# One core, a two-layer streaming encoder step: which engine divides the attention powers, and the order of two VectorE lists

**Profile.** The page is one execution under the profiler, slowest core; times in us unless marked ns, Lnnn a source line. Parts: engine busy times, 40 slices in busy tenths (PEclk is TensorE's granted clock), DMA queues, the critical chain, the costliest instruction groups (busy, mean ns, idle before and its releaser), DMA issues.

```text
span 2695.9 us, 40972 instructions
## 1 busy us (share of the span) xinstructions
PE 2640.4 (98%) x17188; PEld 2579.6 (96%) x17188; DVE 1433.8 (53%) x2358; ACT 622.9 (23%) x1316; POOL 933.4 (35%) x435
## 2 busy tenths in 40 slices
PE   8998999999999999999999999999999999999997
PEld 7886899999999999999999977999999999999997
DVE  7966555444444444667773058654444444444566
ACT  4548331000000000224132157331000000000043
POOL 3311234333333344333433310224443433333430
PEclk9999999999999999999999999999999999999999
DMA  4101211111111111113133232311111111111111
GB/s 146 50 17 64 80 47 48 48 40 47 43 44 47 48 48 47 48 48 129 47 90 102 95 102 90 136 40 48 47 48 47 40 48 40 47 48 48 55 40 65
DMA packets 65488, 162.49 MB, mean 60 GB/s; under 512 B 7696, under 2 KB 36368, under 8 KB 64408
## 3 DMA queue, kind: packets, MB, share of 16 engines
q1 hardware_dynamic: 35312, 115.17, 13.7%
q10 hardware_dynamic: 29992, 44.70, 4.9%
HBM read 139.43 MB, written 20.42 MB: 59 GB/s over the span
## 4 chain that ended last, share of the span: by engine, by line
PE 91%; DVE 4%; ACT 3%; issue 1%; ACTq 0%; DVEq 0%
PE ps L456 29%; PE ps L458 29%; PE ps L457 29%; PE ps L978 1%; DVE uc L1299 1%; PE ps L684 0%; ACT ss L1931 0%; PE ps L702 0%; PE ps L908 0%; PE ps L668 0%; ACT ck L2115 0%; DVE lr L1322 0%; PE ps L563 0%; ACT L2143 0%; ACT L2165 0%
## 5 line engine op out<-in xcount | busy, mean ns | idle before, releaser
L456 PE MATMUL ps<-xh,wh 128*128 128x352 f32 x3432 | 1117.0, 325 | 19.2 <-DVE xl L1014 12.2
L457 PE MATMUL ps<-xl,wh 128*128 128x352 f32 x3432 | 1110.3, 324 | 0.0
L458 PE MATMUL ps<-xh,wl 128*128 128x352 f32 x3432 | 1110.3, 324 | 0.0
L540 POOL TENSOR_TENSOR wh<-raw,seeds 128x1024 fp32r<-128x1024 f32 x195 | 398.8, 2045 | 1377.7 <-PE ps L458 1343.5
L456 PEld LDWEIGHTS ps<-xh,wh 128*128 128x128 f32 x3432 | 648.2, 189 | 27.0 <-issue 19.1
L457 PEld LDWEIGHTS ps<-xl,wh 128*128 128x128 f32 x3432 | 648.3, 189 | 1.7
L458 PEld LDWEIGHTS ps<-xh,wl 128*128 128x128 f32 x3432 | 648.2, 189 | 0.0
L542 POOL TENSOR_TENSOR wl<-raw,wh 128x1024 fp32r<-128x1024 f32 x208 | 525.1, 2525 | 206.3 <-ACT wh L1714 127.8
L1129 DVE TENSOR_TENSOR tmpa<-ps,rstd 128x352 f32<-128x352 f32 x132 | 69.1, 524 | 720.1 <-PE ps L458 711.2
L456 PE MATMUL ps<-hh,wh 128*128 128x352 f32 x1056 | 340.4, 322 | 0.0
L458 PE MATMUL ps<-hh,wl 128*128 128x352 f32 x1056 | 340.0, 322 | 0.0
(11 more groups left out here) (267 smaller groups left out, 2325.9 us busy)
## 6 DMA issues: line engine op xcount, KB each, us to landing
raw<-wstream SPq DMA_DIRECT2D x208, 512.0 KB, 3.6
vod<-stage ACTq DMA_DIRECT2D x72, 128.0 KB, 1.9
vb<-vod ACTq DMA_DIRECT2D x9, 512.0 KB, 4.0
ob<-vod ACTq DMA_DIRECT2D x9, 512.0 KB, 3.8
x<-xT ACTq DMA_DIRECT2D x2, 2112.0 KB, 8.2
xsave<-x ACTq DMA_DIRECT2D x1, 4224.0 KB, 13.1
x<-xsave ACTq DMA_DIRECT2D x1, 4224.0 KB, 13.4
yT<-ybuf SPq DMA_DIRECT2D x6, 704.0 KB, 3.3
```

Source lines behind the costliest of these rows:

```text
L456: pe.matmul(out, whi, mhi, start=first, stop=False)
L457: pe.matmul(out, whi, mlo, start=False, stop=False)
L458: return pe.matmul(out, wlo, mhi, start=False, stop=last)
L540: pool.tensor_tensor(hi, raw[:, r, :], zero, ALU.add).then_inc(hi_made, 1)
```

**Timings so far.**

- Time, median of 3 runs: 2697.84 us (2696.9 to 2699.97)
- The profiled execution: its own time, and its span: 2697.7 us, 2695.9 us
- TensorE busy (matmul): 2640.4 us, 98%
- VectorE / ScalarE / GpSimd busy: 1433.8 / 622.9 / 933.4 us
- Chain that ended last: TensorE 91%, VectorE 4%, ScalarE 3%

**Reference program.**

```python
def _attend(q, k, v, bias, sinks):            # layer 0
    s = jnp.einsum('...qkgd,...skd->...kgqs', q, k) * (B_HEAD_DIM ** -0.5) + bias
    sink = jnp.broadcast_to(sinks[:, :, None, None], s.shape[:-1] + (1,))
    p = jax.nn.softmax(jnp.concatenate([s, sink], axis=-1), axis=-1)[..., :-1]
    return jnp.einsum('...kgqs,...skd->...qkgd', p, v)

def _mlstm_chunk(carry, xs):                  # layer 1
    ...
    num = jnp.einsum('nthd,..', s, v) + w_prev * jnp.einsum('..', q, c_m)
    den = s.sum(axis=-1) + w_prev * jnp.einsum('nthd,nhd->nht', q, n_m)
    norm = jnp.maximum(jnp.abs(den), jnp.exp(-m_t))
    h = num / norm.transpose(0, 2, 1)[..., None]
    ...
    c_new = decay[..., None, None] * c_m + jnp.einsum('nhs,nshd,nshe->nhde', ws, k, v)
    n_new = decay[..., None] * n_m + jnp.einsum('nhs,nshd->nhd', ws, k)
```

**Modification.** Four things move. The powers of both halves of the first four query blocks (`h` 0 to 7) are divided by VectorE; from block 4 on ScalarE divides the odd halves as before. The high parts of weight blocks 14 to 17 (the first four of the output projection) are made by GpSimd instead of ScalarE. In query blocks 1, 2, 5 (and 7, where nothing stands between) VectorE empties the fill's accumulator after it has biased the next half ("distances") instead of before. In each chunk of layer 1 the eight updates of the memory stand ahead of the denominators in VectorE's list instead of behind them.

```diff
--- before.py
+++ after.py
@@ -214,7 +214,7 @@
         high_made = sem("high_made")
 
 
-        ACT_HIGH = [1, 2, 3] + [B0_OUT + j for j in range(4)] + [b for b0 in (B0_FFN, B1_GATE, B1_FFN) for b in (b0, b0 + 1)]
+        ACT_HIGH = [1, 2, 3] + [b for b0 in (B0_FFN, B1_GATE, B1_FFN) for b in (b0, b0 + 1)]
         zero_ready = sem("zero_ready")
         block_done = sem("block_done")
         acc_done = sem("acc_done")
@@ -389,8 +389,10 @@
 
         FILL_A = {0: 4, 1: 6, 2: 7, 4: 9, 5: 11, 6: 12, 7: 14}
         FILL_B = {0: 5, 3: 8, 4: 10, 6: 13, 8: 15}
-
-        HIGH_AT = {1: (B0_OUT, B0_OUT + 1), 2: (B0_OUT + 2,), 3: (B0_OUT + 3,)}
+        def act_divides(h):
+
+            return h % 2 == 1 and h >= 8
+
 
         FILL_BANK = (7, 6, 5, 4) + 12 * (7,)
 
@@ -672,7 +674,10 @@
 
             def transpose_p(h):
                 w = q_cols(h // 2)[1]
-                pe.wait_ge(p_ready[h % 2], h // 2 + 1)
+                if act_divides(h):
+                    pe.wait_ge(p_ready[1], h // 2 - 4 + 1)
+                else:
+                    pe.wait_ge(p_ready[0], h + 1 - max(0, h // 2 - 4))
                 if h == 0:
 
                     pe.wait_ge(fill_free, 4)
@@ -1381,7 +1386,7 @@
                 r = [sm[0:w, h % 4, j, :] for j in range(6)]
                 dve.wait_ge(exp_done, h + 1)
                 step(dve.tensor_tensor(r[4], r[4], r[3], ALU.add))
-                if h % 2 == 1:
+                if act_divides(h):
                     dve.reciprocal(r[5], r[4]).then_inc(sums_ready, 1)
                     return
                 step(dve.reciprocal(r[5], r[4]))
@@ -1454,10 +1459,14 @@
                     maxima(2 * n + 4)
                 if n + 1 < NQ:
                     shares(2 * n + 3)
-                filled(FILL_A.get(n))
+
+                if n in FILL_B:
+                    filled(FILL_A.get(n))
                 if n + 2 < NQ:
                     biased(2 * n + 5)
                     maxima(2 * n + 5)
+                if n not in FILL_B:
+                    filled(FILL_A.get(n))
                 if n < NT:
                     y_low(n)
                 if n == 3:
@@ -1628,15 +1637,13 @@
                     for h in range(1, H):
                         normalise(h)
                 numerator(3)
+                for u in range(8):
+                    update(n, u)
                 dve.wait_ge(num_read, 1 + 4 * n + 4)
                 step(dve.scalar_tensor_tensor(st[:, 32:36], iq[:, :, HC], -1.0, iq[:, :, HC], ALU.mult, ALU.max))
                 step(dve.tensor_tensor(st[:, 32:36], st[:, 32:36],
                                        cols[:, ds(TAKEN[n], 1), 2, :].rearrange("p a h -> p (a h)"), ALU.max))
                 step(dve.reciprocal(st[:, 36:40], st[:, 32:36]))
-                for u in range(4):
-                    update(n, u)
-                for u in range(4, 8):
-                    update(n, u)
                 if nxt is not None and last is not None:
                     out_low(last)
                 dve.wait_ge(o_in, 16 * (n + 1))
@@ -1935,7 +1942,7 @@
             def divide(h):
 
                 w = q_cols(h // 2)[1]
-                act.wait_ge(sums_ready, h // 2 + 1)
+                act.wait_ge(sums_ready, h // 2 - 4 + 1)
                 act.wait_ge(exp_done, h + 1)
                 for g in range(4):
                     sg = ss[h % 4][0:w, g, :]
@@ -1969,7 +1976,6 @@
 
             exps(0)
             exps(1)
-            divide(1)
             for n in range(NQ):
                 copy_p(2 * n)
                 copy_p(2 * n + 1)
@@ -1985,10 +1991,8 @@
                     act.wait_ge(s_done, 2 * NQ)
                     act.wait_ge(mix_low, LOW_O012)
                     act.dma_start(x[:, 4:8, :], I["xT"][:, 4:8, :]).then_inc(x_in, 16)
-                if n + 1 < NQ:
+                if n + 1 < NQ and act_divides(2 * n + 3):
                     divide(2 * n + 3)
-                for b in HIGH_AT.get(n, ()):
-                    weight_high(b)
                 if n + 2 < NQ:
                     exps(2 * n + 4)
                 if n < NT:
```

**Effect.** The edit hardly moved the run time (+0.18%).

The changed kernel took 2702.74 us (median of 18 runs, 2698.81 to 2705.42) against 2697.81 us of the kernel before (18 runs, 2694.95 to 2699.97): ratio 1.0018, 95% interval 1.0012 to 1.0025. It is slower by 4.9 us where a gain of 8 us was forecast. The profiled execution took 2702.43 us with a span of 2700.6 us.

What follows compares the result with a forecast made beforehand. TensorE, 98% busy, was taken to bound the kernel, so only its idle time could be won. Attention's net -5 us and the memory's -3 us summed to -8 us, giving 2690 us, range 2684 to 2696.

Steps and rivals of the forecast that it cites:

- The gain in attention: Attention: 6 us won by relieving ScalarE, 1 us lost again in block 0, net about -5 us.
- the high parts at no price: Attention: four high parts of 1.04 us, 4.2 us, leave ScalarE; the sum charged nothing for GpSimd making them.
- ScalarE sets the pace from 217 to 244 us, so taking 12 us of work from it wins 6 us.: Attention: ScalarE busy 24.3 of 27 us; removing divisions (7.9 us) and high parts (4.2 us) wins 6 us.
- Emptying the fill later frees the maxima.: Attention: maxima stood behind TensorE's fill in the chain of waits; freeing them counted within the 6 us won.
- the way to a slower kernel: Attention: GpSimd's high parts block VectorE, 8 us, plus divisions, 5 us, giving 2701 us; slower by over 0.2% had chance 0.06.
- One extra division ahead of the emptying of fill 4 loses 1 us.: Attention, block 0: the extra division delays an emptying for which TensorE already waits 1.7 us; 1 us lost.
- The added divisions make VectorE the new pace and cost 5 us.: Attention: four divisions moved to VectorE, with GpSimd's blocks, make it the pace; 5 us in the slower case, chance 0.06.
- Updates ahead of the denominators win 3 us in the memory.: Memory's chunks: updates start before denominators of about 1.4 us; of 4.0 us of TensorE waits about 3 go.
- The slack of 2.5 us: Memory's chunks: later denominators have slack because VectorE waits about 2.5 us per chunk for the decay powers.

Runs made afterwards that it cites:

- the two new orders alone: Kernel before with only fills emptied behind the maxima in blocks 1, 2, 5 and memory updates ahead of denominators; 2696.89 us, ratio 0.9996.

**Why the prediction was wrong.**

**The main cause.** The change gave GpSimd the high parts of four weight blocks, and GpSimd's work then held VectorE in attention's first four query blocks. With these four parts alone put back on ScalarE the kernel took 2695.53 us, 0.9986 of the kernel before (0.9977 to 0.9995), where the whole change took 1.0018 (1.0012 to 1.0025): the move of four instructions costs 8.6 us, give or take 3, more than the whole loss of 4.9. With the odd divisions on ScalarE as well, the same move costs 7.3 us, give or take 3.5 (1.0023 against 0.9996). In the traces attention is 7.1 us shorter with them back (92.5 us from the first copy of transposes to the last full-width one, against 99.6).

**How.** GpSimd started on weight block 14 at the moment fill 4 ended, at 198.23 us; in the kernel before, where ScalarE made the high part, GpSimd's work on that block began at 214.50 us. VectorE's next sum of two four-column operands took 2.31 us instead of 0.15 and ended 0.01 us after GpSimd's low part of the block; the emptying of fill 4 behind it came at 204.58 us instead of 200.67; TensorE's gap grew from 1.7 to 5.3 us; and fill 5 then ran mostly at 1.2 GHz and took 6.7 us instead of 4.0. Gap and clock together explain the 5.0 us by which block 0 is longer than with the parts on ScalarE (2.3 + 2.7). Three of the four long holds in these blocks (the sum of 2.31 us, a division of 3.26 and a rounding of 3.30) lie beside low parts, which GpSimd made before as well: the move does not only add four instructions, it also sets when the others run. With only the emptying of fill 4 moved ahead of that sum the kernel took 2698.61 us, 1.0002 of the kernel before: 4.3 of the 8.6 us, give or take 3. The rest is, as that kernel's trace reads, the same hold on other VectorE instructions in blocks 0 to 3 (a rounding of 3.78 us instead of 1.62) and the clock falls; no run takes it apart. Letting GpSimd start only after each emptying mended block 0 whole but made blocks 1 to 3 5.8 us longer than with the parts on ScalarE (41.5 against 35.7), and the kernel took 2701.19 us, 1.0009 (1.0000 to 1.0018).

The Trainium skill, in "SBUF — State Buffer", section "SBUF: two separate sides", says that VectorE and GpSimd share one pair of ports as "an exclusive lock, not a bandwidth split", which a VectorE instruction with two SBUF inputs needs, and that the one that starts first holds it for its whole instruction. The traces agree: the sum (both inputs in SBUF) went from 0.15 to 2.31 us, the division from 1.22 to 3.26, while the emptying of a fill, with one input in PSUM, took 0.58 us at 222.90 us in the middle of a GpSimd instruction that ran from 222.84 to 225.21.

**Step by step.** The gain in attention and the high parts at no price are the steps that failed and decide the outcome.

- *ScalarE sets the pace from 217 to 244 us, so taking 12 us of work from it wins 6 us.* This step failed. Of the 12 us only 3.8 lay in that stretch of the kernel before (one division of 1.7 us and two high parts of 1.05); the rest lay ahead of it. The four divisions were also 6.8 us and not 7.9, since the four instructions of one overlap (1.7 us, not 4 x 0.496). In the changed kernel VectorE was the busiest engine there, 23.7 us of 27, part of it in holds. Even with the high parts back on ScalarE and the divisions still moved, attention is only 1.2 us shorter than before (92.5 against 93.7). Idle time of TensorE (7.5 us there) was taken as if one engine's relief would fill it; in that run the relief handed a part of the wait on: TensorE waited 5.7 us for the copies of the transposes instead of 8.4, but 3.0 us for the emptying of fill 4 instead of 1.7.
- *Emptying the fill later frees the maxima.* Not borne out. With the two new orders alone attention took 94.9 us against 93.7, and its trace has a clock fall at 234 to 242 us that the kernel before has not; the mean granted clock was 0.994 to 0.995 in all eleven runs of it, against 0.995 to 0.997 in the runs of the kernel before.
- *Four high parts of 1.04 us leave ScalarE at no price in the sum.* This is the step that turned the sign. On GpSimd they took 2.30 us each, beside four low parts of 2.4, and VectorE's two-input instructions paid: in these blocks their excess over unheld length grew from 2.1 us (one instruction in the kernel before) to 7.3 us (3.5 in the sums, 2.0 in the divisions, 1.8 in the roundings). The prediction named this as the way to a slower kernel and put 13 us on it, 8 for the holds and 5 for the divisions (from 2690 us that makes 2703, not the 2701 it gave). The cause was right. Its 8 us come near the 8.6 measured for the move, in part by luck: the holds themselves grew by 5.2 us, and the clock, which it did not count, cost 2.7 us in fill 5 alone. The term was left out of the sum, though one such hold of 2.29 us stood in the trace of the kernel before.
- *One extra division ahead of the emptying of fill 4 loses 1 us.* Right: with the high parts on ScalarE the gap is 2.97 us instead of 1.68.
- *The added divisions make VectorE the new pace and cost 5 us.* They do not cost: with the odd divisions back on ScalarE and the high parts left on GpSimd the kernel took 2704.88 us, 1.0023, no better than the whole change.
- *Updates ahead of the denominators win 3 us in the memory.* Right in size in this trace, by other parts. The memory ran 2.9 us shorter (124.5 against 127.4; 124.5 to 126.8 in the seven traces with the new order). A steady chunk takes 15.3 us instead of 15.9, twice what the waits alone gave (six of about 0.3 us). The denominators took 1.3 to 1.6 us ahead of the updates in six chunks of the kernel before, held beside a GpSimd addition of 1.27 us; behind the updates, in the steady chunks, they take 0.6 and run clear of it. The first chunk is 2.3 us shorter; but in the second chunk the denominators, now behind the updates, were held by GpSimd's weight work (3.6 us instead of 0.6), TensorE waited 3.5 us for the weighed scores that VectorE makes next, and that chunk took 17.0 us instead of 14.0. The slack of 2.5 us that the prediction gave the denominators stood in one chunk; in six others it was 1.6.
- *The clock.* The sum had no term for it. In the trace of the kernel before TensorE ran at full clock from 196 to 290 us; in the changed kernel's it fell to half twice (about 204 to 212 and 238 to 246 us), and the first fall made fill 5 2.7 us longer.

The traced parts come near the measured 4.9 us: attention +5.9, memory -2.9, 0.35 ahead of attention, and +1.5 between the two stages, where the change moves nothing. That last part is the clock too. Between the stages the kernel before falls to half clock at about 292 to 298 and 1364 to 1368 us, the changed kernel at about 300 to 304 and, for twice as long, 1368 to 1376 us; the granted clock that is missing there, added up in steps of 2 us, is 3.4 us before and 5.1 us after. Over all eight traces that part of the program takes from 1276.9 to 1279.9 us, and the three shortest miss 1.7 us each. Why the later fall lasts longer is open.

**What stays open.** Whether the added divisions on VectorE pay: 2.7 us by two ratios whose intervals overlap. And why the new orders come with a clock fall at 234 to 248 us. Each trace is one execution, but the mean granted clock is on record for every run and agrees with the traces: 0.993 to 0.994 in all 18 runs of the changed kernel, 0.995 to 0.997 in 54 of the kernel before.

**What to carry to other kernels.**

Before moving work to an engine that looks idle, ask whom it holds while it runs: GpSimd was busy a third of the span, but four instructions of 2.3 us on it cost 8.6 us, give or take 3, where ScalarE was spared 4.2. Look at when the moved work can begin: here it was released by the very event (the end of a fill) whose follow-up on VectorE TensorE was waiting for. Where the bottleneck engine's gaps are a few us long, allow for a second price of a longer gap: beside the idle time, the matmuls behind it may run at half clock, which here cost 2.7 us behind a gap of 5.3.

**What the runs showed of the hardware that was not expected.**

- The hold goes both ways: GpSimd's high part took 2.51 us at 198.23 us, where VectorE's division had started first (197.76 to 198.98), against 1.89 us when nothing was in its way.
- The length of a gap alone does not tell whether the clock falls. It fell behind gaps of 5.26 and 3.00 us in the changed kernel, and stayed at full behind gaps of 3.30 us in the kernel before (222 us) and of 2.97 us with the high parts on ScalarE. In that same run it fell at 236 us, behind gaps of 1.97 and 1.11 us.
